# Attention of a hybrid decoder step: keys and values first, heads in pairs on halves of the array, mask and minimum in one VectorE pass

## What was changed

The QKV stage computes keys and values first (`qkv_tile`; SyncE loads in that order). The sums of squares are made inside the stage, between its units: for the two key tiles as before over all 520 columns but with a full 128x128 averaging matrix (set by VectorE, two DMAs of constants go), for the query tiles as a product that leaves one number for a token in its row (`query_stat`), 2 columns each. Keys are scaled by both gains (`kp`), queries are not scaled at all: their factor goes into the pass over the scores. Values and cached keys are turned inside the stage too.

After it, heads go in pairs `j`: head 2j on array rows or columns 0 to 63, head 2j+1 on 64 to 127, alternating (`scores(j, half)`, `pv(j)`). The mask is no longer a matmul: a VectorE pass `tensor_tensor_reduce` for each head and block reads scores and mask, scales, writes the result to SBUF and keeps its minimum (`masked`). The exponentials work in place in SBUF, with six buffers of probabilities. The division stays on VectorE (`weights`). All seven turned pieces are copied by ScalarE. The sample heads' steps are spread over the first four pairs. TensorE waits for `op_ready` 3 before `wo`, then for each tile as it needs it. GpSimd's loop and SyncE's wait for `scr_out` are as before.

```diff
+def qkv_tile(n, b):
+    return 2 * n + b + (8 if isinstance(n, int) and n < 2 else -4)
...
+            def tile_square(u, n):
+                act.wait_ge(evac, u + 3)
+                if n >= 2:
+                    act.wait_ge(sem("qk_stat"), n - 1)
+                act.activation(sq[n % 2][:], tiles(qkvT, qkv_tile(u // 2, u % 2)),
+                               ACT.Square).then_inc(sem("qk_sq"), 1)
...
             def attn_exp(a):
-                b = a % 2
                 act.wait_ge(sem("maxed"), a + 1)
-                if a >= 2:
-                    act.wait_ge(sem("p_turned"), a - 1)
+                low, s, r = soft_of(a)
                 for blk in range(NB):
-                    lo = P if blk == 0 else 0
-                    act.activation(probs[b][:, blk * 256 + lo:(blk + 1) * 256],
-                                   ps[:, 2 * b + blk // 2, (blk % 2) * 256 + lo:(blk % 2) * 256 + 256],
-                                   ACT.Exp, bias=soft[:, 16 * b + 4 + blk:16 * b + 5 + blk], scale=SCALE,
-                                   accum_out=soft[:, 16 * b + 8 + blk:16 * b + 9 + blk])
+                    v = probs[a % 6][:, blk * 256 + lowest(blk):blk * 256 + 256]
+                    act.activation(v, v, ACT.Exp, bias=low[:, blk:blk + 1], scale=-1.0,
+                                   accum_out=s[:, blk:blk + 1])
...
+                act.activation(probsT[a % 2][:], ps[:, 4:6, :].rearrange("p b c -> p (b c)")[:, 0:7 * P],
+                               ACT.Copy).then_inc(sem("pT_odd" if a % 2 else "pT_even"), 1)
...
+            def masked(j, half):
+                dve.wait_ge(sem(f"scored{half}"), j + 1)
+                for e in range(2):
+                    a = 2 * j + e
+                    for blk in (2 * half, 2 * half + 1):
+                        lo, c0 = lowest(blk), (blk % 2) * 256
+                        n = 8 * j + 2 * blk + e
+                        h = a_head(a)
+                        ins = dve.tensor_tensor_reduce(
+                            probs[a % 6][:, blk * 256 + lo:blk * 256 + 256],
+                            ps[:, 2 * e + half, c0 + lo:c0 + 256], mask[:, lo:256],
+                            nq_rms[:, n:n + 1], nsink[:, h:h + 1], ALU.add, ALU.min,
+                            soft_of(a)[0][:, blk:blk + 1])
+                    if half:
+                        ins.then_inc(sem("maxed"), 1)
+                    elif e == 1:
+                        ins.then_inc(sem("first_taken"), 1)
...
+            masked(0, 0)
+            masked(0, 1)
+            query_rstd(1)
...
+            weights(0)
+            masked(1, 0)
+            masked(1, 1)
+            weights(1)
+            for j in range(NPR):
+                if j + 2 < NPR:
+                    masked(j + 2, 0)
+                if j + 1 < NPR:
+                    weights(2 * j + 2)
+                if j in (1, 2):
+                    attn_out(j - 1)
+                if j + 2 < NPR:
+                    masked(j + 2, 1)
...
+                if j + 1 < NPR:
+                    weights(2 * j + 3)
...
+            def query_stat(t):
...
+                s, bank = sq[t % 2], 7 - t // 4
+                for blk in range(NB):
+                    c0 = (t % 4) * 8 + 2 * blk
+                    ins = pe.matmul(ps[:, bank, c0:c0 + 2], s[:, blk * P:(blk + 1) * P],
+                              head_mean[:].rearrange("p (e c) -> p e c", e=2)[:, :, 0], start=True, stop=True)
...
+            for u in range(12):
+                unit("qkv", u // 2, u % 2, hx_hi, hx_lo, (hx_ready, 0) if u == 0 else None)
...
+                elif u in (2, 3):
+                    key_stat(u - 2)
+                elif u == 4:
+                    values_turn()
+                elif u >= 5:
+                    query_stat(u - 5)
+                if u in (6, 7):
+                    keys_turn(u - 6)
+                if u == 7:
+                    rows_turn()
...
+                for blk in (2 * half, 2 * half + 1):
...
+                    for e in range(2):
+                        r = slice(64 * e, 64 * e + 64)
+                        ins = pe.matmul(ps[:, 2 * e + half, c1 - w:c1],
...
+                                        kp[p][r, k0 * P:k0 * P + w], start=True, stop=True)
...
+            for j in range(NPR):
+                turn(2 * j)
+                if j + 2 < NPR:
+                    scores(j + 2, 0)
...
+                turn(2 * j + 1)
+                if j + 2 < NPR:
+                    scores(j + 2, 1)
...
+                pv(j)
+            pe.wait_ge(op_ready, 3)
+            pe.wait_ge(sem("maxed"), HEADS)
             stage("wo", op_hi, op_lo, (op_ready, 1))
```

More of the change, by code:

```diff
@@ L704, in _ @@
[L704 to L711, removed]
@@ L718, in attn_turn @@
                 if a >= 2:
[L719 to L733, removed]
@@ L1019, in _ @@
[L1019 to L1027, removed]
@@ L1092, in _, with attn_out, sample_max @@
-            attn_out(HEADS - 1)
+            def attn_out(j):
+                dve.wait_ge(sem("o_hi"), j + 1 if j < 2 else j + 2)
+                tt(tiles(op_lo, j)[:, 0:SEQ], ps[:, out_bank(j), :], tiles(op_hi, j)[:, 0:SEQ].bitcast(F32),
+                   ALU.subtract).then_inc(op_ready, 1)
+            def sample_max():
+                dve.wait_ge(sem("s_turned"), 1)
+                after(dve.tensor_reduce(s_soft[:, 0:1], ps[:, 7, P:2 * P], AX.X, ALU.max))
+                ts(s_soft[:, 1:2], s_soft[:, 0:1], -SCALE, nsink_row[:], ALU.mult,
+                   ALU.min).then_inc(sem("s_maxed"), 1)
@@ new lines, in sample_norm, with sample_out @@
+            def sample_norm():
+                dve.wait_ge(sem("s_exp"), 1)
+                after(tt(s_soft[:, 4:5], s_soft[:, 2:3], s_soft[:, 3:4], ALU.add))
+                after(dve.reciprocal(s_soft[:, 5:6], s_soft[:, 4:5]))
+                ts(s_pr[:], s_pr[:], s_soft[:, 5:6], None, ALU.mult).then_inc(sem("s_pr_done"), 1)
+            def sample_out():
+                dve.wait_ge(sem("o_hi"), 3)
+                sc = ps[:, 7, 384:384 + NS * KT].rearrange("p (n k) -> p k n", n=NS)
+                tt(op_lo[:].rearrange("p (k t) -> p k t", k=KT)[:, :, SEQ:TOK], sc,
+                   op_hi[:].bitcast(F32).rearrange("p (k t) -> p k t", k=KT)[:, :, SEQ:TOK],
+                   ALU.subtract).then_inc(op_ready, 1)
@@ L1392, in _ @@
+            scores(0, 0)
+            scores(0, 1)
+            query_stat(7)
+            pe.wait_ge(sem("qn_sq_done"), 1)
+            pe.wait_ge(sem("q_sd"), 1)
+            pe.matmul(ps[:, 7, 64:128], head_mean[:], qn_sq[:], start=True, stop=True).then_inc(sem("qn_stat"), 1)
+            scores(1, 0)
+            scores(1, 1)
+            pe.wait_ge(sem("ksT_done"), 2)
             pe.wait_ge(sem("ksT_new"), 1)
-            q3 = qkvT[:].rearrange("p (t c) -> p t c", t=12)
+            pe.wait_ge(sem("q_new_done"), 1)
```

489 lines of the change are left out of this document (278 added, 211 removed).

## What the kernel has to compute

```python
q = rmsnorm(q.reshape(n, l, 4, 4, 64), q_gain)        # 16 query heads, 4 key heads of 64
k = rmsnorm(k.reshape(n, l, 4, 64), k_gain)
...
scores = einsum('nbqkgd,nbskd->nbkgqs', qb, kk) * 64 ** -0.5   # blocks of 128 queries, 256 keys
valid = (diff >= 0) & (diff < 128) & (kpos >= 0)
scores = where(valid, scores, -inf)
probs = softmax(concatenate([scores, sink_col], -1))[..., :-1]  # one learned sink per head
o = einsum('nbkgqs,nbskd->nbqkgd', probs, vv).reshape(n, l, 1024) @ w_o
```

## Where the time went without the edit

| | |
|---|---|
| time, median of 3 executions | 1272.03 us (1254.83 to 1272.52) |
| profiled execution, its own time | 1270.31 us |
| its span, first to last instruction | 1268.5 us |
| TensorE busy | 1199.8 us, 95% |
| VectorE busy | 726.9 us, 57% |
| ScalarE busy | 450.4 us, 36% |
| GpSimd busy | 394.5 us, 31% |
| mean granted TensorE clock | 0.948 |

### One profiled run, no edit

One profiled execution on the slowest core, in us unless ns is written; L12 is line 12 of the kernel. 1 busy time (PEld: TensorE's weight loads), 2 busy tenths in 40 slices (PEclk: granted clock), 3 DMA queues, 4 the chain that ended last, 5 costly groups with the idle time before them and its releaser, 6 DMA issues.

```text
span 1268.5 us, 25324 instructions
## 1 busy us (share of the span) xinstructions
PE 1199.8 (95%) x9702; PEld 1153.2 (91%) x9710; DVE 726.9 (57%) x1164; ACT 450.4 (36%) x748; POOL 394.5 (31%) x833
## 2 busy tenths in 40 slices
PE   5998799899999999999999777999999999999998
PEld 4985566799999999999998777999999999999998
DVE  6653277467777525776533673454767732676731
ACT  5221245344444213444442123233544411444410
POOL 6046666677878767300003264000000000000000
PEclk9996599999999999999996588999999999999999
DMA  7320200123335333222655232222222322322323
GB/s 245 135 79 25 77 26 26 51 91 120 104 123 178 125 105 109 98 96 98 245 147 134 80 101 79 79 87 96 83 86 99 102 92 73 100 83 99 101 92 103
DMA packets 51206, 129.13 MB, mean 102 GB/s; under 512 B 16940, under 2 KB 20268, under 8 KB 51152
## 3 DMA queue, kind: packets, MB, share of 16 engines
q1 hardware_dynamic: 46880, 115.54, 27.9%
q0 software_dynamic: 4272, 12.89, 2.8%
HBM read 109.91 MB, written 18.21 MB: 101 GB/s over the span
## 4 chain that ended last, share of the span: by engine, by line
PE 86%; DVE 7%; ACT 3%; DMA 2%; issue 2%; SPq 0%; ACTq 0%; DVEq 0%
PE ps L1293 25%; PE ps L1295 25%; PE ps L1294 25%; PE ps L1487 2%; ACT probs L692 2%; PE ps L1337 1%; DVE probs L1052 1%; PE ps L1531 1%; PE ps L1492 1%; DMA x<-in_xT 1%; PE ps L1383 1%; DVE soft L1036 1%; PE ps L1539 1%; DMA rots<-e_scr 1%; PE ps L1452 1%
## 5 line engine op out<-in xcount | busy, mean ns | idle before, releaser
L1293 PE MATMUL ps<-hx_hi,w_hi 128*128 128x260 f32 x1600 | 454.3, 284 | 17.7 <-DVE w_lo L842 11.6
L1295 PE MATMUL ps<-hx_hi,w_lo 128*128 128x260 f32 x1600 | 452.6, 283 | 0.0
L1294 PE MATMUL ps<-hx_lo,w_hi 128*128 128x260 f32 x1600 | 451.2, 282 | 0.0
L590 ACT ACTIVATE w_hi<-w_raw 128x1024 fp32r<-128x1024 f32 (+1 forms) x156 | 175.9, 1127 | 494.7 <-PE ps L1295 494.7
L1293 PEld LDWEIGHTS ps<-hx_hi,w_hi 128*128 128x128 f32 x1600 | 301.6, 189 | 20.2 <-DVE w_lo L842 10.9
L1295 PEld LDWEIGHTS ps<-hx_hi,w_lo 128*128 128x128 f32 x1600 | 301.5, 188 | 0.0
L1294 PEld LDWEIGHTS ps<-hx_lo,w_hi 128*128 128x128 f32 x1600 | 301.4, 188 | 0.1
L842 DVE TENSOR_TENSOR w_lo<-w_raw,w_hi 128x1024 fp32r<-128x1024 f32 (+1 forms) x156 | 205.8, 1320 | 102.4 <-ACT w_hi L590 102.3
L1293 PE MATMUL ps<-hid_hi,w_hi 128*128 128x260 f32 x704 | 199.1, 283 | 0.0
L1294 PE MATMUL ps<-hid_lo,w_hi 128*128 128x260 f32 x704 | 198.7, 282 | 0.0
L1295 PE MATMUL ps<-hid_hi,w_lo 128*128 128x260 f32 x704 | 198.7, 282 | 0.0
(11 more groups left out here) (246 smaller groups left out, 1741.3 us busy)
## 6 DMA issues: line engine op xcount, KB each, us to landing
w_raw<-in_wup SPq DMA_DIRECT2D x88, 512.0 KB, 3.2
w_raw<-in_wdn SPq DMA_DIRECT2D x32, 704.0 KB, 4.0
w_raw<-in_wglu SPq DMA_DIRECT2D x16, 512.0 KB, 3.3
w_raw<-in_wqkv SPq DMA_DIRECT2D x12, 512.0 KB, 3.3
w_raw<-in_wo SPq DMA_DIRECT2D x8, 512.0 KB, 3.4
g_scr<-rec POOLq DMA_DIRECT2D x8, 512.0 KB, 3.0
c_scr<-rec POOLq DMA_DIRECT2D x8, 512.0 KB, 3.0
wst<-g_scr SPq DMA_DIRECT2D x8, 512.0 KB, 8.1
```

Of the source, the lines that this page charges most:

```text
L590: act.activation(w_hi[b][:, 0:kt * P], w_raw[b][:, 0:kt * P], ACT.Copy).then_inc(hi_done, 1)
L1293: pe.matmul(out, wh, xh, start=(k == 0), stop=False)
L1294: pe.matmul(out, wh, xl, start=False, stop=False)
L1295: ins = pe.matmul(out, wl, xh, start=False, stop=(k == kt - 1))
```

## Expected

TensorE was taken as the bound, waiting in attention: 1270.3 less 81.3 saved there plus 12 in QKV gives 1201.0, plus 23 for late GpSimd tables and half clock makes 1224 us, range 1197 to 1247.

## Measured

Faster: a run takes 3.4% less time than it did.

The kernel after takes 1223.87 us (median of 4, 1223.57 to 1224.79) against 1271.8 before on the same chip: ratio of the mean times 0.966, 95% interval 0.961 to 0.971. Forecast were 1224 and a range of 1197 to 1247. The executions of before spread from 1254.83 to 1272.52, and the traces show the spread in the state-space stage (last `dn01` product to first `glu` product): 121.4 us at a granted clock of 0.68 in before (1270.31 us), 102.3 us at 0.87 in experiment 11, which is before with one wait moved (1253.28 us), and 121.9 us at 0.69 in after. The profiled execution took 1223.88 us, its span 1222.1. Attention, from QKV's last eviction to the first `wo` product, takes 80.4 us instead of 153.3. QKV is 11.5 us longer, and at the end of `up01` TensorE stands still for 12.2 us.

A forecast was written before the change was run, and what follows sets the result against it.

The forecast's parts named there:

- QKV stage, +12 us: Sums, transposes and refills put between QKV units lengthen the stage on TensorE by about 12 us (8 to 18).
- A pair on TensorE: In attention, turns 1.7, scores 1.9 and values 1.65 make 5.2 us per two heads instead of 10.2.
- VectorE, 7.7 us a pair: In attention, masked passes 3.1, division 4.0 and op_lo 0.6 make VectorE the bound of a pair of heads.
- six rounds at 7.7 with 1.2 net for the sample heads: 47.4: Attention's middle part on VectorE, after a 15.0 us start and before the last weights, takes 47.4 us.
- Attention, 72 us: From the end of QKV to the first wo product 72 us instead of 153.3, leaving TensorE 69.3 us ahead.
- The tables: GpSimd's table sets become late: 0.24 set is missing at the end of up01, stalling TensorE 21 us before dn01.
- This second bound hides most errors of the first: Attention longer by up to some 15 us would move the total by only 1 or 2 us, as GpSimd catches up.
- Tables in time: Rival: GpSimd is a little faster in the feed-forward stages, so no stall before dn01, 1201 us; chance 0.17.
- Tables later: Rival: dense VectorE work in attention slows GpSimd to 64.1 us a set, 23 us more, 1247 us; chance 0.12.
- Half clock: Rival: TensorE runs attention at half clock, 10.4 us a pair, up to +22 us, about 1224 us; chance 0.13.
- Halves that don't overlap: Rival: array halves don't overlap in attention, a pair takes TensorE 8.9 us, +10 us, total 1225 us; chance 0.07.
- No single pass: Rival: VectorE's masked pass in attention is dear, 1.67 us or more each, +69 to +98 us; chance 0.03.

The follow-up runs named there:

- experiment 11: The kernel before with SyncE issuing the first dn01 weights ahead of its wait for the last table store: 1270.65 us, ratio 0.998.
- experiment 6: The kernel after with a pair's scores and values issued head by head, not alternating: 1217.9 us; with dn01 weights also ahead of the table wait: 1216.04 us.
- experiments 3 and 9: The kernel after with 16 VectorE additions ahead of the masked passes: 1237.9 us; the kernel after with outputs made ahead of exponentials and division: 1216.47 us.
- experiments 1 and 2: The kernel after with two pairs of dn01 weights issued ahead of the table wait: 1207.93 us; with bb and states computed earlier in QKV: 1210.17 us.
- experiment 10: The kernel of 1202.7 us (weights and outputs first) with the masked pass split into scale-and-add, reductions and small minima: 1231.62 us.

## Review

### Why the prediction was right, step by step

**QKV stage, +12 us**: measured +11.5 (88.08 to 99.58), with no wait of TensorE in it (the terms written down add up to 12.7). `bb_done` was forecast near 85; GpSimd begins at 85.5.

**A pair on TensorE**: values forecast 1.65, measured 1.68; scores 1.9 against 2.06 busy, which is the same, since the busy time has a tail that the distance of starts (1.91 in the earlier trace rows) hasn't; turns as forecast. That alternating is what gives the values most of their overlap is shown (experiment 6). The scores keep their 2.06 us head by head in groups of four, so for them alternating isn't what pays.

**VectorE, 7.7 us a pair**: the masked pass was priced at 0.42 and is 0.47 from start to start, 3.45 instead of 3.1 a pair. The prologue came to 16.3 us (forecast 15.0), the last weights to 6.4 (5.9), the tail to 3.8 (3.7). *The step that was mis-sized is "six rounds at 7.7 with 1.2 net for the sample heads: 47.4"*: they took 53.9. With the outputs moved they took 48.0, so the sum of VectorE's work was right (the division came to 1.8 a head and not 2.0, which offsets the dearer pass) and left out one wait: `pv(j)` hangs on `op_lo` of the pair before, that stands behind a division, and VectorE then waits for the next scores. Of the 6.4 us of such waits 1.6 lie ahead of the first round's passes and stay when the outputs are moved. At these gaps TensorE was also granted its lower level (1.2 GHz) in places: the mean clock is 0.86 from 119 to 155 us in after, 1.00 in the version without them.

**Attention, 72 us**: 80.4, so TensorE was 61.4 us ahead at `wo`, not 69.3.

**The tables**: two sets done before `wo` in 94 us (forecast 1.85 in 87), the last store at 546.8 (forecast 548), the first `dn01` product at 556.4 (forecast 558). The chain behind the store took 2.4 + 4.1 + 1.4 + 1.6 us as written. Since `up01` ended at 544.2 and not at 537, the stall was 12.2 us and not 21. Both are one error: 1201 + 8 and a stall of 12 instead of 1201 and a stall of 21, with about 2 us of half clock behind either (2.4 measured).

**"This second bound hides most errors of the first"** is why the forecast was met, and it is true with a condition that I had not seen. That it was met to the microsecond is luck: the state-space stage took 121.9 us in after, as in the profile that I summed against (121.4), where experiments that don't touch it had 115.7 to 121.1. +18.2 us of attention by ScalarE cost 2.4, +16.5 by VectorE's reductions cost 1.5, +16.8 by its additions cost 14.0. And it doesn't hold downwards: with `wo` 4.3 us earlier the total fell by 7.4, since the tables moved too. I had reckoned GpSimd's progress as proportional to time; in the `up` stages it keeps step with VectorE's units, and the stall was the same 12 us after 4.3 us less and 16.8 us more of attention (experiments 3 and 9).

**The rivals.** *Tables in time*: not so in after, but experiments 1 and 2 built that case, 1208 and 1210; with the rounds of attention near their forecast length (48.0 against 47.4, attention in all 75.8 against 72) it gave 1202.7, where the prediction had 1201. *Tables later*: fell, the sets of attention took 46.4 us. It took dense VectorE work as what slows GpSimd; what counts is the operands in SBUF, and attention's masked passes and `op_lo` read one. The divisions do collide with GpSimd, but there it is mostly VectorE that waits, some 5 us in all. *Half clock*: in parts, some of the 6.5 us that the rounds were late; not separated from the waits. *Halves that don't overlap*: priced +10 us of attention and a total of 1225. Only the values lost overlap when issued head by head; `wo` then came 9.0 and 14.5 us later in two traces, and the totals were 1216 and 1218. *No single pass*: fell, 0.54 us busy; taken apart it cost 29 us more (experiment 10).

### What to carry to other kernels

When a change takes much time out of one stage, look for what was early by less than that on another engine or queue, and price it; here a wait that was free by 77 us cost 12 us and its clock. Moving that wait behind two loads was worth as much as bringing the engine behind it forward (1208 and 1210 us, with ranges that overlap). Ahead of giving VectorE work beside a busy GpSimd, count the SBUF operands: a pass that reads PSUM and one tile left it its full pace, and a reduction nearly so. A division from SBUF to SBUF left it its pace too, but was itself held up.

### What the runs showed of the hardware that I had not expected

- 16 additions of 1024 columns with two SBUF operands (1.25 us each) delayed GpSimd by 12.1 us; 16 reductions of 1.21 us by 0.6.
- A division of 256 columns, SBUF to SBUF with one operand, took 0.35 us alone and up to 0.89 beside GpSimd's products of 0.61 to 0.74 us.
- GpSimd's table work ended 2.6 us behind the end of `up01` in three kernels whose attention differed by 21 us.
- A VectorE pass that adds a mask, scales and keeps the minimum costs 0.47 us for 128x256 from start to start, its readout of 82 ns included; without the minimum 0.39.
- ScalarE's exponentials took 499 ns from SBUF where they took 472 from PSUM.
- Products on the two row halves overlapped also in groups of four a half (0.93 us for eight); on the column halves fourteen of one ahead of fourteen of the other lost most of it (2.86 against 1.75 us).
